# Two-layer hybrid trunk: weight chunks cut along K, a reordered first step, and three dots taken ahead of the sums

**Profiler page.** One profiled execution on the slowest core, in us unless ns is written; L12 is line 12 of the kernel. 1 busy time (PEld: TensorE's weight loads), 2 busy tenths in 40 slices (PEclk: granted clock), 3 DMA queues, 4 the chain that ended last, 5 costly groups with the idle time before them and its releaser, 6 DMA issues. The chain is left out here.

```text
span 1620.8 us, 15665 instructions
## 1 busy us (share of the span) xinstructions
PE 1327.0 (82%) x4028; PEld 669.4 (41%) x4028; DVE 996.7 (61%) x2731; ACT 654.6 (40%) x2036; POOL 966.8 (60%) x1030
## 2 busy tenths in 40 slices
PE   7788878998786888897886787889979767777776
PEld 5575433444452443443452343445446323222222
DVE  1426996763573995664556796746447698444443
ACT  2422444552242454553324443445424435333332
POOL 0004666777564576677656566557765767777772
PEclk9799998999998999999999999899999999999999
DMA  9235999999999999999999999999999999999996
GB/s 337 73 130 207 407 408 408 402 409 404 407 398 404 366 400 407 405 410 410 402 404 399 386 400 402 392 362 396 404 406 406 409 386 392 410 409 410 409 410 256
DMA packets 209912, 609.46 MB, mean 376 GB/s; under 512 B 18336, under 2 KB 76960, under 8 KB 209824
## 3 DMA queue, kind: packets, MB, share of 16 engines
q0 software_dynamic: 147456, 536.94, 83.7%
q1 hardware_dynamic: 60384, 69.14, 12.2%
q10 hardware_dynamic: 1984, 2.38, 0.4%
HBM read 607.34 MB, written 1.05 MB: 375 GB/s over the span
## 5 line engine op out<-in xcount | busy, mean ns | idle before, releaser
L760 PE MATMUL pe_sum<-rows_uv,diag 128*128 128x512 f32 x2048 | 981.8, 619 | 239.2 <-DMA rows_uv<-in_experts_v,expert 162.7
L1007 DVE SCALAR_TENSOR_TENSOR rows_uv<-rows_uv,h_bank 128x1024 f32<-128x1024 f32 x512 | 608.7, 1219 | 277.6 <-DMA rows_uv<-in_experts_u,expert 269.6
L1355 POOL DMA_INDIRECT rows_uv<-in_experts_u,expert x512 | 482.8, 943 | 417.3 <-DVE rows_uv L1007 150.9
L760 PEld LDWEIGHTS pe_sum<-rows_uv,diag 128*128 128x128 f32 x2048 | 376.8, 195 | 798.9 <-issue 647.9
L1366 POOL DMA_INDIRECT rows_uv<-in_experts_v,expert x512 | 483.5, 944 | 210.4 <-issue 129.8
L519 ACT ACTIVATE gelus<-dots 128x1 f32<-128x1 f32 x512 | 101.5, 198 | 445.9 <-DVE rows_uv L1007 445.2
L530 ACT ACTIVATE diag<-id_sb,weights 128x128 f32<-128x128 f32 x512 | 205.6, 402 | 16.8
L524 ACT ACTIVATE weights<-gelus,gate 128x1 f32<-128x1 f32 x512 | 150.6, 294 | 16.6
L872 PE MATMUL s_bank<-ring,hT 128*128 128x308 f32 x320 | 89.1, 434 | 5.3 <-ACT hT L588 4.7
L872 PEld LDWEIGHTS s_bank<-ring,hT 128*128 128x128 f32 x320 | 62.5, 196 | 35.0 <-issue 9.9
L639 ACT ACTIVATE z<-s_bank,rstd 128x308 f32<-128x308 f32 x27 | 13.9, 516 | 119.7 <-PE s_bank L872 119.6
(11 more groups left out here) (179 smaller groups left out, 889.0 us busy)
## 6 DMA issues: line engine op xcount, KB each, us to landing
ring<-in_w_in SPq DMA_DIRECT2D x20, 1232.0 KB, 17.8
ring<-in_w_out SPq DMA_DIRECT2D x13, 1024.0 KB, 16.1
ring<-in_w_q SPq DMA_DIRECT2D x13, 1024.0 KB, 29.3
rows_uv<-in_experts_u,expert POOLq DMA_INDIRECT x512, 12.4
rows_uv<-in_experts_v,expert POOLq DMA_INDIRECT x512, 13.0
rows_uv<-in_w_in SPq DMA_DIRECT2D x4, 1232.0 KB, 13.8
rows_uv<-in_w_out SPq DMA_DIRECT2D x2, 1024.0 KB, 12.6
z<-in_ffn_gains SPq DMA_DIRECT2D x4, 512.0 KB, 7.0
```

The costliest lines, as they stand in the source:

```text
L760: last = nc.tensor.matmul(pe_sum[c][:, :], diag[:, i % DIAGS, :], rows_uv[:, 1, p % SLOTS, c * CH:(c + 1) * CH], start=(p == PE_SLOTS[0]), ...
L1007: V.scalar_tensor_tensor(rows_uv[:, 0, b, :], rows_uv[:, 0, b, :], 1.0, h2_bank[:, :], ALU.mult, ALU.mult, accum_out=dots[:, p:p + 1]).the ...
L1355: G.indirect_dma_start(rows_uv[:, 0, b, :], None, experts_u, bass.IndirectOffsetOnAxis(ap=expert[:, tile % T, p:p + 1], axis=0)).then_inc( ...
```

**Timings so far.**

| what | before |
|---|---|
| device time, median of 3 | 1619.4 us (1618.18 to 1620.49) |
| the profiled execution, its own time | 1622.64 us |
| its span | 1620.8 us |
| mean granted TensorE clock | 0.965 |
| PE / DVE / ACT / POOL busy | 82% / 61% / 40% / 60% |
| moved by DMA | 609.46 MB, mean 376 GB/s |
| weight chunks, KB each | w_in 24 x 1232, w_out and w_q 32 x 1024 |
| first gather issued (POOL L1355) | at 137.7 us |
| VectorE idle ahead of adding the sums (L1038 <- PE L760) | 36.1 us in 4 |

**Task.**

```
h = rmsnorm(x, norm_mix)
z = h @ w_in                                  # 1024 x 2464, split into four head groups
oa, ob, oc, od = diff_attention, latent_attention, spatial_gating, dilated_attention (of z)
x = x + concat(oa, ob, oc, od) @ w_out        # 1024 x 1024
h = rmsnorm(x, norm_ffn)                      # PEER layer:
q = h @ w_q                                   # 8 heads x 128
s = q . sub_keys;  top 16 of 128 x 128 pairs per head -> eidx, gate g   # 128 experts per row
a = gelu(sum_d h * exp_u[eidx])               # 16384 experts, 4 KB a row
x = x + sum_k (g * a) * exp_v[eidx]
```

**Change tried.**

- A weight chunk was all eight K blocks of 308 (w_in) or 256 columns (w_out, w_q). It is now four K blocks (half of K) of 616 or 512 columns. A z piece, a projection half and a query half now read two chunks; a place is given back when the pair's last user is done.
- Only in the first step: two w_in chunks instead of one are loaded ahead of the block, the loads after them have another order, the first norm column is loaded ahead of the block, the second tile's transposes (`next hT`) come after z piece 1 instead of behind the attention, and its pieces 0 and 1 (was: 0) are taken ahead of the mix. The second step computes pieces 2 and 3 only.
- Matmuls wait for the half of hT that they read.
- A gather of the first step waits for the z pieces that read its own memory (pairs 4, 5 and 6, 7), not all of them for piece 7.
- VectorE takes three dots of the new tile ahead of the old tile's sums and of the barrier.

```
@@ -58,7 +58,7 @@
     WC = IN_W // NW
-    HALF = CH // 2
+    KH = KC // 2
     RING = 4
@@ -74,6 +74,8 @@
     PARTS = 4
+    AHEAD = 3
     PART = PICKS // PARTS
@@ -130,10 +132,10 @@
             jobs += ([("z", c)] if c in z_here(z_kept) else []) + BETWEEN.get(c, [])
-        jobs += [("qkT", "dil")] + turn("diff") + turn("mla") + turn("dil")
-        if both:
-            jobs += [("next hT", 0), ("next hT", 1)]
-        jobs += more(0) + [("mixT", 0), ("mixT", 1), ("h2T", 0), ("h2T", 1)]
+            if both and c == 1:
+                jobs += [("next hT", 0), ("next hT", 1)]
+        jobs += [("qkT", "dil")] + turn("diff") + turn("mla") + turn("dil") + more(0, 1)
+        jobs += [("mixT", 0), ("mixT", 1), ("h2T", 0), ("h2T", 1)]
         for j in range(2):
@@ -143,7 +145,7 @@
-        return (1, 2, 3) if z_kept else range(NW)
+        return (2, 3) if z_kept else range(NW)
@@ -297,17 +300,17 @@
             def cols(w, first, n):
-                return w[layer:layer + 1].rearrange("o (k p) n -> p (o k) n", p=P)[:, :, first:first + n]
+                return w[layer:layer + 1].rearrange("o (k p) n -> p (o k) n", p=P)[:, c % 2 * KH:c % 2 * KH + KH, first:first + n]
             if c < NW:
-                return cols(w_in, c * WC, WC)
-            c -= NW
-            return cols(w_out if c < 4 else w_q, c % 4 * HALF, HALF)
+                return cols(w_in, c // 2 * 2 * WC, 2 * WC)
+            return cols(w_out if c < NW + 4 else w_q, (c - NW) % 4 // 2 * CH, CH)
...
-            n = WC if c < NW else HALF
-            return places[place][:, 0:KC * n].rearrange("p (k n) -> p k n", k=KC)
+            n = 2 * WC if c < NW else CH
+            return places[place][:, 0:KH * n].rearrange("p (k n) -> p k n", k=KH)
@@ -425,7 +428,7 @@
                     if c < NW:
-                        sp.wait_ge(s_filled, S_AT["next z" if both else "z", c] + 1)
+                        sp.wait_ge(s_filled, S_AT["next z" if both else "z", c // 2 * 2 + 1] + 1)
                     elif c < NW + 4:
@@ -455,14 +458,16 @@
                     if both:
-                        load(1)
+                        load(2)
+                        for i in range(1, T):
+                            sp.dma_start(x[:, i, :], x_in[i * P:(i + 1) * P, :]).then_inc(x_loaded[i], 16)
+                        sp.dma_start(rope_sb[:, :, :, :], rope).then_inc(const_loaded, 16)
+                        load(3)
+                        load(4)
                         sp.dma_start(mask_sb[:, :, :], masks).then_inc(const_loaded, 16)
-                        sp.dma_start(rope_sb[:, :, :, :], rope).then_inc(const_loaded, 16)
                         sp.dma_start(tri_sb[:, :], triangle).then_inc(const_loaded, 16)
                         sp.dma_start(lay[:, :, :], layer_consts.rearrange("l p n -> p l n")).then_inc(const_loaded, 16)
-                        for i in range(1, T):
-                            sp.dma_start(x[:, i, :], x_in[i * P:(i + 1) * P, :]).then_inc(x_loaded[i], 16)
-                        for c in range(2, NW + 2):
+                        for c in range(5, NW + 2):
                             load(c)
@@ -490,8 +495,9 @@
                         if both:
-                            wait_used(sp, NW + 6)
-                            sp.dma_start(chunk_at(0, NW), chunk_source(NW, nxt[0])).then_inc(place_loaded[0], 16)
+                            for place, c in ((1, 1), (0, NW + 6)):
+                                wait_used(sp, c)
+                                sp.dma_start(chunk_at(place, NW + place), chunk_source(NW + place, nxt[0])).then_inc(place_loaded[place], 16)
                         else:
@@ -566,7 +572,8 @@
-                        act.dma_start(col[:, :], columns[one].rearrange("o p n -> p (o n)")).then_inc(col_loaded, 16)
+                        if gat:
+                            act.dma_start(col[:, :], columns[one].rearrange("o p n -> p (o n)")).then_inc(col_loaded, 16)
@@ -637,6 +644,12 @@
                                 own.go(A.activation(z[:, c * WC:(c + 1) * WC], take("z", c)[:, 0:WC], ACT.Copy, scale=factor), s_emptied)
+                            if both and c == 1:
+                                for j in range(2):
+                                    bank = take("next hT", j)
+                                    for k in range(4 * j, 4 * j + 4):
+                                        own.go(A.activation(next_hT[:, k, :], bank[:, k % 4 * P:(k % 4 + 1) * P], ACT.Copy,
+                                                            scale=col[:, C_MIX + k:C_MIX + k + 1]), s_emptied if k % 4 == 3 else scalar_step)
                         emptied_z[0] = z_chunk(end) + 1
@@ -657,7 +670,7 @@
                         act.wait_ge(x_loaded[1], 16)
-                        own.go(A.activation(wide[:, 1, :], x[:, 1, :], ACT.Square, accum_out=sumsq[:, NEXT:NEXT + 1]), next_squared)
+                        own.go(A.activation(squares, x[:, 1, :], ACT.Square, accum_out=sumsq[:, NEXT:NEXT + 1]), next_squared)
                         act.wait_ge(next_squared, 1)
@@ -691,13 +704,6 @@
                     turned("dil")
-                    if both:
-                        banks = [take("next hT", j) for j in range(2)]
-                        for k in range(KC):
-                            own.go(A.activation(next_hT[:, k, :], banks[k // 4][:, k % 4 * P:(k % 4 + 1) * P], ACT.Copy,
-                                                scale=col[:, C_MIX + k:C_MIX + k + 1]), s_emptied if k % 4 == 3 else scalar_step)
                     act.wait_ge(mix_done, 1)
@@ -867,27 +873,32 @@
-                    def z_chunk_of(bank, chunk, left):
+                    def z_chunk_of(name, c, hT_name, left):
+                        chunks = [loaded(c // 2 * 2 + half) for half in range(2)]
+                        bank = fill("s", name, c)
                         for k in range(KC):
-                            last = nc.tensor.matmul(bank[:, 0:WC], left[:, k, :], chunk[:, k, :], start=(k == 0), stop=(k == KC - 1))
+                            if hT_name and k % KH == 0:
+                                s_done(hT_name, k // KH)
+                            last = nc.tensor.matmul(bank[:, 0:WC], left[:, k, :], chunks[k // KH][:, k % KH, c % 2 * WC:c % 2 * WC + WC],
+                                                    start=(k == 0), stop=(k == KC - 1))
                         last.then_inc(s_filled, 1)
-                    def next_z(*chunks):
+                    def next_z(*pieces):
                         if both:
-                            for c in chunks:
-                                chunk = loaded(c)
-                                bank = fill("s", "next z", c)
-                                s_done("next hT", 1)
-                                z_chunk_of(bank, chunk, next_hT)
+                            for c in pieces:
+                                z_chunk_of("next z", c, "next hT", next_hT)
...
                         if c in z_here(z_kept):
-                            chunk = loaded(c)
-                            bank = fill("s", "z", c)
-                            if not z_kept:
-                                s_done("hT", 1)
-                            z_chunk_of(bank, chunk, next_hT if z_kept else hT)
+                            if z_kept:
+                                z_chunk_of("z", c, None, next_hT)
+                            else:
+                                z_chunk_of("z", c, "hT", hT)
+                        if both and c == 1:
+                            pe.wait_ge(x_loaded[1], 16)
+                            for j in range(2):
+                                turn_wide("next hT", j, x[:, 1, :])
                         if c == 4:
@@ -934,11 +945,7 @@
                     turn_and_weigh("dil")
-                    if both:
-                        pe.wait_ge(x_loaded[1], 16)
-                        for j in range(2):
-                            turn_wide("next hT", j, x[:, 1, :])
-                    next_z(0)
+                    next_z(0, 1)
@@ -949,10 +956,10 @@
                             chunk = loaded(NW + 2 * c + half)
-                            s_done("mixT", 1)
-                            for k in range(KC):
-                                last = nc.tensor.matmul(bank[:, half * HALF:(half + 1) * HALF], hT[:, k, :], chunk[:, k, :],
-                                                        start=(k == 0), stop=(k == KC - 1))
+                            s_done("mixT", half)
+                            for k in range(KH):
+                                last = nc.tensor.matmul(bank[:, :], hT[:, half * KH + k, :], chunk[:, k, :],
+                                                        start=(half == k == 0), stop=(half == 1 and k == KH - 1))
                         last.then_inc(v_filled, 1)
@@ -962,12 +969,12 @@
                         bank = fill("s", "peerq", j)
-                        s_done("h2T", 1)
```

(37 more changed lines are left out.)

**After the run.** Change in run time: -0.92%.

The changed kernel takes 1605.4 us (median of 4 runs, 1604.43 to 1606.11) against 1619.95 us (median of 4, 1618.18 to 1622.88): a ratio of 0.9908, 95% interval 0.9891 to 0.9925. It is 14.5 us faster. Its profiled execution took 1606.11 us with a span of 1604.3 us, against 1622.64 and 1620.8 us; the rest of this text compares spans where it reads traces.

What follows compares the result with a forecast made beforehand. DMA engines were taken to bound the kernel from the first gather, TensorE and its chain before. 1619.4 less 9 (packets), 3 (opening) and 1 (dots) gave about 1607 us, range 1597 to 1617.

Steps and rivals of the forecast that it cites:

- Packets: Weight loads: halving about 53,000 packets, some 38,000 beside gathers, at 9 ns each saves 11 us; 9 us counted.
- Opening: First step up to the first gather: earlier loads, less waiting and sooner gathers, less an added piece, together 3 us off.
- z's 4.7 us wait for hT: First step's z: halves of hT, the earlier norm column and wider chunks should give 3 us.
- ScalarE's wait ahead of the second tile's z: First step: the 2.4 us wait for the second tile's hT goes.
- The added piece: Second tile's z, ahead of the mix: eight matmuls more cost 3.4 to 4.7 us, at 588 ns.
- The sooner release of the gathers: First gathers, which waited for next z piece 7, may go about 2 us sooner.
- Three dots ahead: VectorE at tile changes: dots fill waiting time but may delay the sums; 1 us off or nothing.
- The other side: Middle steps: paired places make TensorE wait, gathers starve some 5 us at three handovers, 1624 us; slower had 0.06.

**Why the prediction was right, and which of its steps missed.**

The largest cause of the 14.5 us is that the weights' packets are twice as long: with the packets of before put back alone the kernel takes 1612.1 us instead of 1605.4, 6.7 us. The new order of the first step is needed beside it: with wide chunks but the opening of before (and matmuls that wait for the whole of hT in every step, and no dots ahead, which are worth nothing) the kernel takes 1615.75 us instead of 1605.2, 10.6 us. Most of that only pays for what the new cut of the chunks costs the opening if nothing else is done, 7.0 us by the first gather (144.72 against 137.71 us). Net, the opening gave 4.2 us up to the first gather and 2.0 us up to the 33rd. What is left, some 3 to 6 us, has no cause that a run shows.

- **Packets: right, a little large.** It was forecast that half as many packets would save 9 ns each, 11 us beside the gathers, and 9 us were counted. The traces show 8.3 ns a packet, and 6.7 us of time with that part alone undone: this term was mis-sized by 2.3 us. The sum assumed that nearly all of the DMA time saved beside the gathers becomes kernel time; some stretches there aren't bound by DMA, as the gathers wait for VectorE (343 GB/s from 175 to 195 us in the changed kernel), but how much of the saving falls into them wasn't measured. The count of about 53,000 weight packets was low as well: 28672 went away by halving, so there were 57344; the 38,000 of them beside the gathers, on which the sum rests, are about right. The Trainium skill, page "DMA: Bandwidth & Descriptors", section "Why small descriptors are slow (HBM only)", names a fixed cost of about 3 cycles a packet, and descriptor data of 32 bytes besides; at the 850 MHz of its section "Where 436 GB/s comes from", 3 cycles are an estimate of 3.5 ns. These traces show more, 8.2 to 8.3 ns for each packet saved at 1024 and 1232 bytes; the measurement decides.
- **Opening: a sum near the result, from wrong terms.** Forecast were 3 us, and 4.2 came before the first gather (4.9 to 5.3 in the other kernels with the same opening). The failed step: z's 4.7 us wait for hT was to shrink, with the column early and hT in halves. hT did come 1.4 us sooner, but z started at 11.51 us instead of 11.07, because TensorE now waits for two chunks ahead of the first matmul, and its wait of 4.7 us became one for the second chunk. ScalarE's wait ahead of the second tile's z (2.4 us) is gone as counted, and the transposes' 1.9 us there have moved to an earlier place. The added piece was put at 3.4 to 4.7 us, eight matmuls at 588 ns. The 588 ns were of a stretch at the low clock (0.50 from 80 to 85 us), matmuls overlap so that 16 of them took only 6.6 us, and a piece is 16 records in the profile and not eight; at the high clock a piece takes 5.0 us (20.1 us for four). The two pieces together took 3.5 us more than the one before (10.09 against 6.60) at another clock, so that figure doesn't confirm the forecast. The sooner release of the gathers was counted rightly (about 2 forecast, 1.7 measured). Not seen was the clock: 1.00 instead of 0.73 from 90 to 95 us, and 1.7 us off the projection (7.11 us instead of 8.83, and 7.14 with the narrower matmuls of before at the high clock); what raised it is open, since the kernel with wide chunks and the old opening still has waits there of 2.42 and 1.59 us and has the projection at 7.11 us too. Nor was it seen how much the opening had to win back, nor that only 2.0 of the 4.2 us would be left at the 33rd gather, which waits for a dot in both kernels, with VectorE busy 24.2 of the 25 us from 165 to 190.
- **Three dots ahead: right in the mechanism.** 1 us or nothing was forecast; without them the kernel takes 1605.2 us instead of 1605.4. The new rows land 6.5 us after the last dot, the sums are added a little later, and GpSimd's gather that waits for the fourth dot of the new tile goes out at the same distance, 28.7 us.
- **The other side didn't come.** Places given back in pairs were to make TensorE wait for chunks and starve the gathers, at 1624 us. TensorE's wait for w_in is 4.7 us in the whole execution and all of it is the opening's, and it has none for w_out or w_q. (Three stops of 5 us on 1607 us would have been 1622 us.)
- **A change that the sum left out.** One w_out chunk of 1.05 MB moved from the gathers' stretch into the opening. By the rate of 404 GB/s it would be 2.6 us; put back, it cost nothing (1603.65 us), for the stretch it left has had a gap since.

So that 1607 us was near 1605.4 us is partly luck: the packets' term was 2.3 us too large, the opening's 1.2 us too small at the first gather, the dots' up to 1 us too large, and a gain that no term named made up for it. The profiled executions put that gain at 5.5 us behind the first gather (12.3 us, of which the packets are 6.8, 1477.6 against 1470.8 us); by the medians it is some 3 us, as the profiled execution of the kernel before was 2 us or more above its median. The kernel with the packets of before has the gain too, so it doesn't come from the packets, and neither the dots, nor the moved chunk, nor the projection's column width brings it. Nor is it the z piece that the second step no longer computes: up to the 513th gather, well past that step, the kernel with the packets of before is no faster than the kernel before (748.7 us from the first gather against 747.8). It wins between the 513th and the 801st gather, in the second layer (419.2 against 424.9 us, at 401 instead of 397 GB/s). Why gaps fall otherwise there, no run shows, and part of it may be the chance of the one profiled execution.

**What to carry to other kernels.**

When DMA bounds a stretch, count packets as well as bytes: two views give the cost of a packet (each queue's time over its packets, against its bytes), and it is worth a change of layout even at 1 KB. A cut that makes every consumer wait for two transfers has a price where the pipeline is still empty; reorder the start with it, have the first matmuls wait only for the part that they read (not tried here), and look there for waits that can be filled with work. An earlier start is worth what is left of it where the next limit sets in: read it some dozens of transfers later, and not at the first. Work moved into someone's wait is worth nothing if that wait isn't what the next stage hangs on, and bytes taken out of a stretch save time only if DMA was its limit.

**What the runs showed of the hardware that was not expected.**

- At the high clock 16 matmul records of 512 columns took 7.11 us and 32 of 256 columns 7.14 us: these float32 matmuls cost by the column, and the number of instructions didn't matter. A z piece of eight matmuls in the source is 16 records in the profile.
- Weights alone (20 to 30 us, w_in for the most part) moved at 362 to 364 GB/s in packets of 1232 bytes, at 391 in packets of 2464, and gathers of 4 KB rows at 410, with the engines' busy share at 1.03 to 1.07.
- After a low stretch that ended between 80 and 90 us, TensorE's clock dipped once more in some openings and not in others with much the same waits: to 0.73 from 90 to 95 us before the change, behind stops of 0.65 and 1.98 us; to 0.66 from 115 to 120 us with wide chunks and the old opening, which had stood at 1.00 behind a stop of 1.59 us; and not at all after the change.
